# Both dot products of a slot ahead of the slot's front work on VectorE

## The edit

VectorE's order within a slot is altered. The second dot of a slot, which stood between the two halves of the front step, is now made right behind the first, before `weigh` and the front step. The first slot of a tile's picks is left alone: its two dots stay between the halves, since their input is made by that slot's front work or shortly before it.

```diff
                     tu = u_tile(re)
                     if tu is not None and r:
                         dot_row(tu, 2 * r)
+                        dot_row(tu, 2 * r + 1)
                     j = (re - 1) * GROUPS + (r - 1) // 8 - 1
                     if r % 8 == 1 and 0 <= j < TILES * GROUPS:
                         weigh(j)
@@
                         finish(re - 2)
                     if tu is not None and not r:
                         dot_row(tu, 0)
-                    if tu is not None:
-                        dot_row(tu, 2 * r + 1)
+                        dot_row(tu, 1)
                     if k is not None:
                         front_b(tf, k)
```

## What the kernel has to compute

```python
s = einsum('thcd,hckd->thck', q, sub_keys)
s1, i1 = top_k(s[:, :, 0], 16); s2, i2 = top_k(s[:, :, 1], 16)
cand = (s1[..., :, None] + s2[..., None, :]).reshape(T, 8, 256)
top, pos = top_k(cand, 16)
idx = i1[pos // 16] * 128 + i2[pos % 16]
gates = softmax(top)
u = u_table[idx]                                  # one row of 1024 for each pick
act = gelu(einsum('cd,chkd->chk', x, u)) * gates  # one dot product for each pick
out = einsum('chk,chkd->cd', act, v_table[idx])
```

## Where the time went without the edit

| what | value |
|---|---|
| time, median of 3 runs | 3146.4 us (3145.33 to 3150.24) |
| profiled execution, own time | 3150.36 us |
| profiled execution, span | 3148.6 us |
| busy: TensorE (PE) / VectorE (DVE) / GpSimd (POOL) / ScalarE (ACT) | 2406.5 / 2134.5 / 2094.4 / 858.6 us |
| dots, line 1581 (two forms) | 862.8 + 374.9 us busy; 1218 and 1224 ns each |
| gathers of `u`, line 789, and of `v`, line 807, on GpSimd | 1029.4 and 1017.5 us busy; about 1 us each |
| DMA over the span | 1207.23 MB, mean 383 GB/s |
| issue to landing of a gather | 8.2 us median |

### Its profile

The page is one execution under the profiler, slowest core; times in us unless marked ns, Lnnn a source line. Parts: engine busy times, 40 slices in busy tenths (PEclk is TensorE's granted clock), DMA queues, the critical chain, the costliest instruction groups (busy, mean ns, idle before and its releaser), DMA issues.

```text
span 3148.6 us, 33090 instructions
## 1 busy us (share of the span) xinstructions
PE 2406.5 (76%) x10304; PEld 1214.8 (39%) x10304; DVE 2134.5 (68%) x5664; ACT 858.6 (27%) x2635; POOL 2094.4 (67%) x2164
## 2 busy tenths in 40 slices
PE   8968888877988778766876688776986698865555
PEld 6754445533555433332333233332433243331111
DVE  2486566874659846697657957697667967588442
ACT  5334543214533123111321133112321133111111
POOL 0277666676776767667776677666776676767775
PEclk9989999998999978887988789987998788888889
DMA  9499999999999999999999999999999999999999
GB/s 320 141 345 384 338 400 403 395 381 340 375 395 388 383 409 409 406 390 399 409 408 402 381 394 404 406 397 396 400 400 405 392 403 355 407 405 379 409 409 372
DMA packets 382030, 1207.23 MB, mean 383 GB/s; under 512 B 43424, under 2 KB 84384, under 8 KB 381856
## 3 DMA queue, kind: packets, MB, share of 16 engines
q0 software_dynamic: 294912, 1073.87, 87.1%
q1 hardware_dynamic: 82528, 130.84, 11.6%
q10 hardware_dynamic: 4416, 0.40, 0.1%
HBM read 1197.10 MB, written 7.86 MB: 383 GB/s over the span
## 4 chain that ended last, share of the span: by engine, by line
PE 41%; DMA 16%; DVE 15%; issue 14%; POOL 11%; ACT 3%; SPq 0%; DVEq 0%; ACTq 0%; POOLq 0%
PE psum L1061 20%; DMA big<-in_peer_v,big 10%; PE psum L889 6%; DVE big L1581 6%; POOL big L789 6%; POOL big L807 5%; DMA big<-in_peer_u,big 5%; PE psum L933 4%; PE psum L967 3%; PE psum L1026 3%; PE psum L992 2%; PE psum L949 2%; ACT big L1162 1%; DVE big L1512 1%; DVE big L1504 1%
## 5 line engine op out<-in xcount | busy, mean ns | idle before, releaser
L1061 PE MATMUL psum<-big 128*64 128x512 f32 x4096 | 1206.8, 716 | 588.6 <-issue 579.3
L789 POOL DMA_INDIRECT big<-in_peer_u,big x1024 | 1029.4, 1005 | 482.6 <-issue 246.2
L807 POOL DMA_INDIRECT big<-in_peer_v,big x1024 | 1017.5, 994 | 418.9 <-issue 275.8
L1581 DVE CUSTOM_DVE_ANT_0 big<-big,psum 128x1024 f32<-128x1024 f32 x714 | 862.8, 1218 | 352.8 <-DMA big<-in_peer_u,big 347.5
L1061 PEld LDWEIGHTS psum<-big 128*64 128x64 f32 x4096 | 310.3, 154 | 1206.9 <-issue 1193.6
L1207 ACT ACTIVATE big<-big 128x64 f32<-128x64 f32 x1024 | 294.1, 339 | 829.8 <-PE psum L1061 829.5
L1581 DVE CUSTOM_DVE_ANT_0 big<-big 128x1024 f32<-128x1024 f32 x310 | 374.9, 1224 | 88.0 <-DMA big<-in_peer_u,big 85.6
L1026 PEld LDWEIGHTS psum<-big 128*128 128x128 f32 x2048 | 252.5, 200 | 92.2 <-issue 80.4
L1394 DVE CUSTOM_DVE_ANT_0 big<-psum,big 128x512 f32<-128x512 f32 (+3 forms) x192 | 110.7, 577 | 260.3 <-PE psum L933 256.5
L1026 PE MATMUL psum<-big 128*128 128x128 f32 x2048 | 270.9, 288 | 8.9 <-ACT big L1275 8.9
L933 PE MATMUL psum<-KT,big 64*128 64x512 f32 (+3 forms) x384 | 183.0, 559 | 12.0 <-DVE big L1394 11.2
(11 more groups left out here) (141 smaller groups left out, 2126.0 us busy)
## 6 DMA issues: line engine op xcount, KB each, us to landing
big<-in_w_peer_q SPq DMA_DIRECT2D x104, 512.0 KB, 8.6
big<-in_w_in SPq DMA_DIRECT2D x24, 1024.0 KB, 11.6
big<-in_peer_u,big POOLq DMA_INDIRECT x1024, 8.2
big<-in_peer_v,big POOLq DMA_INDIRECT x1024, 8.2
big<-in_w_out SPq DMA_DIRECT2D x2, 4096.0 KB, 23.0
big<-in_w_out SPq DMA_DIRECT2D x16, 512.0 KB, 8.0
big<-in_w_in SPq DMA_DIRECT2D x28, 256.0 KB, 11.7
V<-in_w_in SPq DMA_DIRECT2D x20, 256.0 KB, 10.9
```

The lines of the kernel that those rows point to most:

```text
L789: nc.gpsimd.indirect_dma_start(out=u_ring[:, g % RU, :], out_offset=None, in_=peer_u, in_offset=bass.IndirectOffsetOnAxis(ap=idx[:, t % 2, ...
L807: nc.gpsimd.indirect_dma_start(out=v_row(g), out_offset=None, in_=peer_v, in_offset=bass.IndirectOffsetOnAxis(ap=idx_v[:, t % 2, c, q:q + ...
L1061: last = nc.tensor.matmul(pAcc[half_rows(c), n, :], sel[:, (g + c) % RD, :], v_row(g + c)[:, n * COLS:(n + 1) * COLS], start=False, stop=( ...
L1581: v.tensor_tensor_reduce(out=row_, in0=row_, in1=hn_ps if g >= MOVE_PICK else hn[:, hn_buf(t), :], scale=1.0, scalar=0.0, op0=ALU.mult, op ...
```

## On the chip

Slower: a run takes 0.99% more time than it did.

The changed kernel takes 3182.38 us (median of 9 runs, 3170.75 to 3189.02), the kernel before 3150.47 us beside it (median of 10, 3145.05 to 3158.27). The ratio is 1.0099, 95% interval [1.0083, 1.0115]: slower by 1%, some 32 us. The profiled execution took 3187.8 us, with a span of 3186.0 us.

The account below looks back on a forecast made before the run. The DMA rate was taken to bound most of the run, VectorE only late selection. Terms of 0, +4, +7 and -5 us summed to +6 us, about 3152 us; the prediction was 3151 us, 8 times in 10 between 3130 and 3185 us.

Parts of the forecast that it names:

- The first mask still ends before TensorE asks for it, 0 us: Ordinary attention slots: VectorE idles 2.13 us before the second mask, so a first mask 1.2 us later leaves the chain's length: 0 us.
- In the four slots that also mix there is less slack, +4 us in all, most of it hidden by the DMA: Four slots per tile mixing two softmax maps: up to 1.2 us each in five wide tiles, mostly hidden: about +4 us.
- five wide tiles: Tiles over which the forecast counted the mixing slots' delay, at up to 1.2 us, for about +4 us in all.
- +7 us in selection, from longer stretches without a freed row: Selection: about 2 us more without a freed row stalls in-order GpSimd longer; +1 us per tile, +7 us.
- -5 us from the second row being freed earlier: Every slot: earlier release of the second row should shorten GpSimd's 124.4 us of waiting for dots: -5 us.
- The rival by which two dots side by side cost the same in every slot: All slots: two releases at once make gathers uneven, each slot paying its share of 31 us; no chance given.

## Afterwards

### Why the direction was right and the size wrong

The forecast was 3151 us, and the kernel was slower by 1% (3182.38 against 3150.47 us). The stated range, 3130 to 3185 us, held this only at its upper end. Slower was given the highest of three chances, but by a hair (0.38 against 0.34 and 0.28), and the sum stood at +6 us where +32 was measured: the direction owes something to luck.

The main cause is the order in the few slots in which VectorE mixes two softmax maps before it masks, four for each tile (front steps 10, 12, 14 and 16). With both dots first in these four steps of a tile and nowhere else, the kernel took 3177.15 us against 3150.13, ratio 1.0096 [1.0063, 1.0129]. From tile 4 on a score row comes in two blocks: TensorE can't start the second before VectorE has masked the first. In tile 6 VectorE is idle for 1.00 us between the two masks when nothing stands there. The second dot, 1.22 us long, filled just that time. Moved ahead, it delays the first mask and leaves the time behind it empty. In these slots of tile 6 VectorE has no wait before the mix or the first mask, so it all counts: at TensorE's higher clock 1.0 us a step (9.06 us from one step to the next instead of 8.07). With the second dot moved only ahead of the masks, behind the mix and away from the first dot, the kernel still took 3169.14 us, ratio 1.0058 [1.0039, 1.0078]: it is the place between the masks that is lost, not the neighbourhood of two dots.

About half of the loss there, by the medians, is TensorE's clock. With both dots first in the mixing slots alone, its idle gap before the second scores grew (1.65 us instead of 0.66 in tile 6, 2.55 instead of 1.07 in the first mixing slot of tile 7), and in the next step it ran at its lower level in five of twelve cases (steps 10, 12 and 14 of four tiles). In tile 7 that made 3.78 us for a product of 2.05, and a granted clock of 0.78 over the stretch from the masks of step 10 to those of step 15. With eight transposes in that gap, whose results nobody reads, the clock was 1.00, the stretch took 36.8 us instead of 45.9 (36.4 before the change, at 0.91), and the kernel took 3163.78 us, ratio 1.0043 [1.0029, 1.0057]. What the same transposes would give the kernel before was not tried, so the share is an estimate. By the Trainium skill, "TensorE: Matmul & The Clock Gate", section "HAM oscillation — how this bites in real kernels", waits between groups of matmuls that are long enough make the clock fall again and again, and what comes next runs cold. This case shows the fall and the slow work behind it (0.78 against 1.00), after gaps of 1.5 to 2.6 us, shorter than those of the section's example; not every such gap was followed by one.

Point by point:

- "The first mask still ends before TensorE asks for it, 0 us" for an ordinary attention slot: right, as far as the interval tells. With the attention steps that don't mix alone reordered the kernel took 3151.3 us, ratio 1.0002 [0.9982, 1.0022].
- "In the four slots that also mix there is less slack, +4 us in all, most of it hidden by the DMA": this is the step that failed. The place was right and the size off by a factor of seven: 27 us measured. The price of up to 1.2 us a slot was right (1.0 us in tile 6); what was wrong is that the DMA hides it, and that the clock was not in the sum at all. The forecast took the rate of 407 GB/s seen in a window of tile 5 as the rate of all, but in the stretch with the mixing slots tiles 6 and 7 move 379 and 346 GB/s before the change: the front is the bound there. Tile 4, at 409 GB/s, lost almost nothing (30.18 us instead of 29.68 in this stretch); tiles 5 to 7 lost 4.9 to 6.4 us each. Tile 5 lost although it had moved 405 GB/s: a full rate did not say how much delay it could still hide. One of its steps alone, in which the clock fell, took 9.97 us instead of 7.23.
- The text ahead of the result gives two score blocks to tiles from 3 on and speaks of five wide tiles. They are four, tiles 4 to 7 (32 masks each in the trace, 16 in tile 3).
- "+7 us in selection, from longer stretches without a freed row": right in kind, half the size. With the selection steps alone reordered (and the slots without a step) the kernel took 3163.89 us, ratio 1.0047 [1.003, 1.0064], about 14 us. Two dots around the index work start 6.45 us apart instead of 4.74, and the late selection of all eight tiles went from 588.6 to 601.9 us, while VectorE's waits for `u` rows within it grew from 17.8 to 29.3 us. That the stretch without a release is the cause was not tried by itself.
- "-5 us from the second row being freed earlier": it did not come. The forecast went by the 124.4 us that GpSimd waited for dots between 1000 and 2800 us; there the wait rose to 130.8 us. It fell only in the first 1000 us, from 97.3 to 38.7 us, and there the wait for `v` rows that TensorE still held rose instead, from 16.6 to 81.7 us.
- Steps of output and norm were not in the forecast, and cost nothing that can be told: reordered alone they gave 3151.37 us, ratio 1.0008 [0.9992, 1.0024].

The rival by which two dots side by side cost the same in every slot falls as the main cause: the mixing steps, 4 of 64 slots, make most of the loss, where it would give them 2 us. A small cost of that kind in the other attention steps, up to 7 us, isn't excluded by the interval. The parts, each reordered alone, add up to 43 us where the whole change costs 32; the noise of the medians allows that. In the profiled execution of the whole change the mixing stretches of tiles 4 to 7 lost 17.9 us and the late selections 11.1 us.

### What to carry to other kernels

An independent piece of work that stands between two dependent ones may be there as cover: before moving it, look at what the neighbour engine does in just that time, and at whether the piece has any idle time behind it. Judge whether a full DMA hides a delay by the rate of every stretch and tile that the delay falls in, not by one of them, and don't take a full rate for slack: tile 5 moved 405 GB/s and lost all the same. Where the delay widens TensorE's gap, count the clock too: here it cost about as much as the delay. Place the windows of two traces by landmarks of the work: in the changed kernel two windows of 25 us that begin 4.4 us apart in the same tile show 409 and 387 GB/s.

### What was not expected of the hardware

- TensorE's clock fell after single gaps of 1.5 to 2.6 us in a stretch in which it was otherwise busy, in five of the twelve mixing steps 10, 12 and 14 of tiles 4 to 7. Eight transposes, 1.09 us together, in that gap held it at 1.00 in tiles 6 and 7 and made a kernel with more work faster by some 13 us (3163.78 against 3177.15 us, measured beside the same kernel before at 3151.02 and 3150.13).
- The mean granted clock of the whole execution hides this: 0.882 before and 0.88 after, with the loss in stretches of some 40 us where it counts.
